# A hybrid attention and recurrence layer on eight cores: weight splits placed ten slabs ahead and behind the steps of the recurrence, and those steps placed by time

## The chip, the cores and the metric

The program runs on all 8 cores of one Trainium2 chip. Every core computes 64 of the 512 tokens' outputs and works on its own window of the sequence; nothing is exchanged. The time is that of the slowest core, in microseconds (us), taken on the device. A core has the engines PE (TensorE, matmul), DVE (VectorE), ACT (ScalarE), POOL (GpSimd) and SP (SyncE, which here only issues transfers), each with its own instruction stream that it works off in order; they wait for each other by semaphores.

## The reference, cut to what matters

One layer of width 2048 on 512 tokens in fp32. Two branches run in parallel, block-sparse attention with 8 heads and a gated linear recurrence (RG-LRU) with 8 blocks of 128 channels; both are merged by sigmoid gates.

```python
h = rms_norm(x, norm_g)
q, k, v, g_attn, xr, g_lru, m_attn, m_lru = split(h @ w_in)
ya = moba_attention(rms_norm(q), rms_norm(k), v) * silu(g_attn)
xr = causal_depthwise_conv(xr, conv_w, conv_b)               # 4 taps
r = sigmoid(xr_block @ w_r + b_r); i = sigmoid(xr_block @ w_i + b_i)
a = exp(-8 * r * softplus(-lam)); mult = sqrt(-expm1(2 log a))
h_t = a_t h_{t-1} + mult_t * i_t * xr_t                      # scan over tokens
yb = h * silu(g_lru)
merged = sigmoid(m_attn) * (ya @ w_up_attn) + sigmoid(m_lru) * (yb @ w_up_lru)
x = x + merged @ w_out
x = x + (p @ w_ple) * sigmoid(rms_norm(x) @ w_ple_gate + b)
```

The recurrence needs `xr` for every token up to the core's own, and attention needs `k` and the values of all of them; everything else is needed for the core's 64 tokens alone.

## The kernel before, in words

**Slabs.** All weights stream through SBUF once, as 268 slabs of 128 x 1024 fp32 (512 KB). `make_schedule` (L68) writes their order down, numbered w = 0 to 267. A *unit* is one output block of 128 columns over all 512 tokens (8 blocks of `xr`, then 8 of `k`), two slabs each. It is computed as three matmuls per 128 x 128 piece, of weights and activations that are each split into a high and a low part (L554 to L556); so a unit slab must be *split* before PE can use it. A *group* slab multiplies the own 64 tokens with 1024 columns by two fp32 matmuls straight from the stage (L564). Behind the units come the *rows* slabs (also split, L577 to L579) with *v* slabs (L590) between, and then group slabs to the end. Between the unit slabs lie three or four group slabs; `FILL_SLABS` of them are kept back for the place behind the last unit.

**The split.** `split_hi` on ACT (L726) rounds a slab to the high part, `split_lo` on DVE (L885) subtracts to get the low part, into one of three buffers. `SPLIT_FOR` (L117) says at which slab of the engines' loops the split of a later slab stands: five slabs ahead of its use, and in each turn ahead of the other steps of that slab number.

**Stages and transfers.** SP issues the loads in slab order (L455). A slab lands in one of 13 stages at first; more areas open as other buffers retire, and load w waits until the slab that lay in its place is used, or split. So load w + 13 follows the use of slab w. After the load of the first v slab SP waits for the last attention scores (`scored`, L461) and only then goes on.

**The chain.** Each of the 8 `xr` units starts a chain of steps that crosses all engines. `xr_take` (DVE): scale the bank and four taps of the convolution (L953, L962). `xc_split`: high part on ACT (L812), low part on POOL (L529), and the 128 x 256 gate weights rounded (L810) and split (L526). `gates` (PE, six matmuls, L670 to L672). `decay` (ACT): two sigmoids, an exp and a tanh (L818 to L826); POOL multiplies (L533). `lru_root`: two products on DVE (L967, L968), then a square root on ACT (L831). `scan`: a product and the scan on DVE (L973, L974), a copy on POOL (L536), and the next head's `decay` waits for that copy. `make_steps` (L191) puts each step at a slab number: `later(e, us)` counts slabs of an assumed duration on from the end e of the unit. Each engine walks the slab numbers in order and does there what belongs to it; PE does its steps right behind the slab's matmuls. A step that is not ready holds up everything behind it on its engine.

**The start.** x arrives in 8 pieces; ACT makes the high parts and squares, DVE the low parts (L893). The squares of each piece are added up in halves by POOL (L505) and DVE (L905); PE adds over the partitions (L656 to L660), and ACT and DVE make the inverse norm `rstd` (L777, L946), which the first `xr_take` needs. Only two square buffers exist, so ACT waits for the adds.

## Time and profile before

| what | value |
|---|---|
| three runs | 554.38, 555.99 and 586.83 us, median 555.99 |
| the profiled execution | 555.28 us, span of its slowest core (core 3) 553.7 us |
| spans of the 8 cores | 549.2 to 553.7 us, mean granted clock 0.963 to 0.974 |
| busy, share of span | PE 87%, DVE 33%, ACT 33%, POOL 10% |
| transfers | 148.14 MB, mean 268 GB/s |

The page cuts the span into 40 slices of 13.8 us and gives the busy tenths of each engine, the granted clock of PE (10ths of 2.4 GHz) and the share of the DMA engines. The trace behind it gives the instructions in order of time with the idle time ahead of them and who ended it (timeline), who waited for whom (waits), the costliest groups (lines), sums for chosen stretches (windows), and the chain of work that ended last. Idle time matters only on the engine, or the queue, that the end waits for in that stretch.

### The profile page before, as it was taken

What the parts mean: (1) busy time and instruction counts of PE and PEld (TensorE: products, weight loads), DVE (VectorE), ACT (ScalarE), POOL (GpSimd) and SP (SyncE); (2) the same over time, 40 slices, a digit from 0 to 9 for tenths busy, and PEclk for the clock granted to TensorE, in tenths of its full rate; (3) what the DMA queues carried; (4) which work ended last, traced back from release to release, by engine and by line L of the source; (5) the groups of instructions that cost most, each with busy time, mean ns of one, the idle gap of its engine ahead of it and who ended that gap; (6) DMA issues with size and microseconds to landing.
All of it is one profiled execution on the core that took longest, in us unless ns stands there. A gap on an engine that the chain in (4) does not pass through costs nothing.

```text
span 553.7 us, 6597 instructions; the slowest of 8 cores (549.2 to 553.7 us)
## 1 busy us (share of the span) xinstructions
PE 483.0 (87%) x2205; PEld 269.6 (49%) x2205; DVE 184.3 (33%) x206; ACT 181.5 (33%) x231; POOL 53.6 (10%) x81
## 2 busy tenths in 40 slices
PE   2949982989959899999999999979999999976674
PEld 1736642456535565565656565527777733311110
DVE  4896263246162543443154061071210010000001
ACT  4952454743525255315034132172222100011000
POOL 1464122020120111100000000000000000000000
PEclk9978986899989899999999999999999999999999
DMA  8995852569665686898868768899999999999994
GB/s 237 336 285 186 222 189 82 166 232 285 221 189 162 189 265 234 277 321 286 296 232 270 265 237 289 300 295 339 329 335 329 339 332 320 344 346 305 341 346 151
DMA packets 41952, 148.14 MB, mean 268 GB/s; under 512 B 4800, under 2 KB 5952, under 8 KB 41920
## 3 DMA queue, kind: packets, MB, share of 16 engines
q1 hardware_dynamic: 40912, 146.80, 80.6%
q10 hardware_dynamic: 1008, 0.92, 0.7%
q8 instruction: 19, 0.31, 0.3%
q14 instruction: 13, 0.11, 0.1%
HBM read 147.18 MB, written 0.52 MB: 267 GB/s over the span
## 4 chain that ended last, share of the span: by engine, by line
PE 53%; DMA 10%; ACT 10%; DVE 9%; issue 9%; SPq 5%; POOL 2%; ACTq 1%; DVEq 0%; POOLq 0%
PE bank L564 19%; PE bank L554 6%; PE bank L555 6%; PE bank L556 6%; SPq L455 5%; DMA late_stages<-w_slabs 4%; DMA stage<-w_slabs 3%; PE bank L577 3%; DVE xc L962 3%; PE bank L590 3%; PE bank L579 3%; PE bank L578 3%; DMA stage<-xT 2%; POOL parts L529 2%; ACT L825 1%
## 5 line engine op out<-in xcount | busy, mean ns | idle before, releaser
L554 PE MATMUL bank<-act,w_hl 128*128 128x512 f32 x256 | 106.4, 416 | 15.0 <-DVE act L893 14.8
L555 PE MATMUL bank<-act,w_hl 128*128 128x512 f32 x256 | 101.6, 397 | 0.0
L556 PE MATMUL bank<-act,w_hl 128*128 128x512 f32 x256 | 101.5, 396 | 0.0
L564 PE MATMUL bank<-stage,x_own 128*64 128x512 f32 x408 | 98.2, 617 | 0.0
L885 DVE TENSOR_TENSOR w_hl<-stage,w_hl 128x1024 fp32r<-128x1024 f32 x34 | 43.2, 1274 | 107.7 <-ACT w_hl L726 107.4
L554 PEld LDWEIGHTS bank<-act,w_hl 128*128 128x128 f32 x256 | 49.0, 191 | 50.2 <-issue 41.0
L556 PEld LDWEIGHTS bank<-act,w_hl 128*128 128x128 f32 x256 | 49.1, 192 | 10.9
L555 PEld LDWEIGHTS bank<-act,w_hl 128*128 128x128 f32 x256 | 49.3, 192 | 9.6 <-issue 0.5
L564 PEld LDWEIGHTS bank<-stage,x_own 128*64 128x64 f32 x408 | 27.2, 141 | 54.1 <-issue 54.1
L726 ACT CAST w_hl<-stage 128x1024 fp32r<-128x1024 f32 x34 | 35.1, 1035 | 2.0 <-DMA stage<-w_slabs 2.0
L670 PE MATMUL bank<-parts,wg_hi 128*128 128x512 f32 x16 | 8.5, 530 | 24.2 <-POOL parts L529 24.2
L836 ACT ACTIVATE k_area<-k_area 128x512 f32<-128x512 f32 x8 | 5.0, 630 | 74.7 <-DVE k_area L1046 74.7
L962 DVE SCALAR_TENSOR_TENSOR xc<-xr_pad,cols,xc 128x512 f32<-128x512 f32 x32 | 25.9, 809 | 3.9 <-DVE xr_pad L953 1.4
L873 ACT ACTIVATE px<-bank,cols 128x512 f32<-128x512 f32 x16 | 11.0, 687 | 48.1 <-PE bank L579 48.1
L577 PE MATMUL bank<-probsT_hi,w_hl 128*128 128x512 f32 x64 | 25.7, 402 | 0.0
L579 PE MATMUL bank<-probsT_hi,w_hl 128*128 128x512 f32 x64 | 25.0, 390 | 0.0
L578 PE MATMUL bank<-probsT_lo,w_hl 128*128 128x512 f32 x64 | 24.9, 390 | 0.0
L1046 DVE TENSOR_TENSOR k_area<-bank,rstd 128x512 f32<-128x512 f32 x8 | 5.5, 688 | 56.0 <-PE bank L556 56.0
L831 ACT ACT_TABLE_LOAD x8 | 10.3, 1283 | 23.2 <-DVE scratch L968 23.2
L670 PEld LDWEIGHTS bank<-parts,wg_hi 128*128 128x128 f32 x16 | 3.7, 229 | 29.2 <-issue 28.7
L818 ACT ACT_TABLE_LOAD x6 | 7.7, 1283 | 29.6 <-PE bank L672 26.9
L564 PE MATMUL bank<-stage,y_own 128*64 128x512 f32 x64 | 15.2, 595 | 0.8 <-ACT y_own L854 0.8
(204 smaller groups left out, 532.2 us busy)
## 6 DMA issues: line engine op xcount, KB each, us to landing
stage<-w_slabs SPq DMA_DIRECT2D x174, 512.0 KB, 7.1
late_stages<-w_slabs SPq DMA_DIRECT2D x29, 512.0 KB, 18.8
lru_stages<-w_slabs SPq DMA_DIRECT2D x21, 512.0 KB, 7.6
ring_stages<-w_slabs SPq DMA_DIRECT2D x12, 512.0 KB, 19.0
stage<-xT SPq DMA_DIRECT2D x8, 512.0 KB, 12.9
probs_stages<-w_slabs SPq DMA_DIRECT2D x8, 512.0 KB, 18.4
soft_stages<-w_slabs SPq DMA_DIRECT2D x6, 512.0 KB, 18.9
stage<-x_rows SPq DMA_DIRECT2D x4, 512.0 KB, 18.8
```

The source lines that it names most:

```text
L455: sy.dma_start(slot(i), src).then_inc(loaded[SLOT[i]], 16)
L554: pe.matmul(dst, hi, act[:, k, 0, :], start=k == 0, stop=False)
L555: pe.matmul(dst, hi, act[:, k, 1, :], start=False, stop=False)
L556: mm = pe.matmul(dst, lo, act[:, k, 0, :], start=False, stop=k == KC - 1)
L564: mm = pe.matmul(dst[a * OWN:(a + 1) * OWN, :], own, slab[:, a * SEQ:(a + 1) * SEQ], start=k == 0, stop=last)
L577: pe.matmul(dst, w_hi[:, split, part], probsT_hi[:, t, :], start=t == 0, stop=False)
L578: pe.matmul(dst, w_hi[:, split, part], probsT_lo[:, t, :], start=False, stop=False)
L579: mm = pe.matmul(dst, w_lo[:, split, part], probsT_hi[:, t, :], start=False, stop=t == TT - 1)
L590: mm = pe.matmul(v_acc[a * OWN:(a + 1) * OWN, i * P:(i + 1) * P], px[:, k % 4, i * P + a * OWN:i * P + (a + 1) * OWN], slab[:, h * P:(h + ...
L726: sc.copy(w_hi[:, at % SPLITS, :], slot(LOAD_OF["w", w])).then_inc(w_hi_ready, 1)
L885: dve.tensor_tensor(w_lo[:, at % SPLITS, :], slot(LOAD_OF["w", w]), w_hi[:, at % SPLITS, :].bitcast(F32), ALU.subtract).then_inc(w_split, 1)
L962: dve.scalar_tensor_tensor(out=xc, in0=xr_pad[:, k + 1:k + 1 + SEQ], scalar=tap, in1=xc, op0=ALU.mult, op1=ALU.add).then_inc(conv_done, 1)
```

## The change

- `SPLIT_LEAD` is 10 instead of 5, and the split now stands behind the other steps of its slab number, on ACT and DVE. The number of split buffers (3), the stages and their order of use stay.
- The chain's steps are placed by time. `CHAIN_US` gives each head a start, at least 14 us (by the assumed slab times) after the head before and not before its unit ends; `when(us)` turns it into a slab number. The square root on ACT becomes a step of its own, `lru_sqrt`, 2 us behind `lru_root`. Within one slab number steps are sorted by `ORDER`.
- The gate weights of head n + 1 are rounded and split within `decay` of head n (`wg_round` on ACT, `wg_rest` on POOL) instead of within `xc_split` of head n + 1.
- The squares go into eight places, so ACT no longer waits for a free one; DVE alone adds them, seven adds of 128 x 1024, four of them behind the last low part of x. The first split of the third and fourth unit slab comes earlier. PE's sum over the tokens (`rstd`) stands behind slab 3 instead of slab 2.
- The scan's result is copied by DVE instead of POOL.
- `FILL_SLABS` is 16 instead of 12: four group slabs move from between the units to behind the last unit. The number of slabs, matmuls and bytes is the same.

```diff
-SPLIT_LEAD = 5
+SPLIT_LEAD = 10
-FILL_SLABS = 12
+FILL_SLABS = 16
...
-YB_AT = later(LAST_LRU, 22)
-SOFT_AT = later(LAST_UNIT, 14)
+DONE_US = list(itertools.accumulate(SLAB_US[kind] for kind, n, s in SLABS))
+def when(us):
+    return next(w for w in range(NW) if DONE_US[w] >= us - 0.6)
+CHAIN_US = [DONE_US[3] + 7]
+for head in range(1, HEADS):
+    CHAIN_US.append(max(DONE_US[UNIT_END[head]], CHAIN_US[-1] + 14))
+YB_AT = when(CHAIN_US[-1] + 24)
+SOFT_AT = later(LAST_UNIT, 16)
...
+ORDER = ["xr_take", "xc_split", "gates", "decay", "lru_root", "lru_sqrt", "scan"]
...
-            if u == 0:
-                at(e, "rstd")
-                e = UNIT_END[1]
-            if u == 1:
-                e = later(e, 6)
-            at(e, "xr_take", u)
-            at(later(e, 3), "xc_split", u)
-            at(later(e, 9), "gates", u)
-            at(later(e, 10), "decay", u)
-            at(later(e, 13), "lru_root", u)
-            at(later(e, 16), "scan", u)
+            us = CHAIN_US[u]
+            at(when(us), "xr_take", u)
+            at(when(us + 4), "xc_split", u)
+            at(when(us + 9), "gates", u)
+            at(when(us + 10), "decay", u)
+            at(when(us + 16.5), "lru_root", u)
+            at(when(us + 18.5), "lru_sqrt", u)
+            at(when(us + 20), "scan", u)
...
-    last = later(LAST_UNIT, 12)
+    last = later(LAST_UNIT, 15)
...
@@ gpsimd
-            for i in range(XT_SLABS):
-                pool.wait_ge(x_squared, i + 1)
-                part = x_sq[:, i % 2, 0:SEQ]
...
-                    pool.tensor_tensor(x_ss, x_ss, part, ALU.add).then_inc(x_added, 1)
...
                     if name == "xc_split":
-                        pool.wait_ge(wg_hi_ready, n + 1)
-                        pool.tensor_tensor(wg_lo[:, :], w_gates[:, :], wg_hi[:, :].bitcast(F32), ALU.subtract)\
-                            .then_inc(wg_split, 1)
+                        if n == 0:
+                            wg_rest(0)
...
                     if name == "decay":
                         pool.wait_ge(i_ready, n + 1)
                         pool.tensor_tensor(i_s, i_s, xc2[:, n % 2, :], ALU.mult).then_inc(ix_ready, 1)
-                    if name == "scan":
-                        pool.wait_ge(scanned, n + 1)
-                        pool.tensor_copy(y_own[:, HEADS + n, :], r_s[:, OWN0:SEQ]).then_inc(h_kept, 1)
+                        if n + 1 < HEADS:
+                            wg_rest(n + 1)
@@ scalar
             def x_square(i):
-                if i >= 2:
-                    sc.wait_ge(x_added, i - 1)
-                    sc.wait_ge(x_added_odd, i - 1)
-                sc.activation(x_sq[:, i % 2, :], slot(LOAD_OF["x", i]), ACT.Square).then_inc(x_squared, 1)
+                src = slot(LOAD_OF["x", i]).rearrange("p (c n) -> p c n", c=PAIR)
+                sc.activation(sq_places[i], src, ACT.Square).then_inc(x_squared, 1)
+            def wg_round(n):
+                sc.wait_ge(gates_loaded, 16 * (n + 1))
+                sc.copy(wg_hi[:, :], w_gates[:, :]).then_inc(wg_hi_ready, 1)
...
             for w in range(len(STEPS)):
-                if w in SPLIT_FOR:
-                    split_hi(SPLIT_FOR[w])
                 for name, n in STEPS[w]:
...
+                        if n + 1 < HEADS:
+                            wg_round(n + 1)
                         if n + 2 < HEADS:
                             xc_bias(n + 2)
-                    if name == "lru_root":
+                    if name == "lru_sqrt":
                         sc.wait_ge(m2_ready, n + 1)
                         sc.activation(m_s, m_s, ACT.Sqrt, bias=tiny[:, :]).then_inc(m_ready, 1)
...
+                if w in SPLIT_FOR:
+                    split_hi(SPLIT_FOR[w])
@@ vector
             def x_add(i):
                 dve.wait_ge(x_squared, i + 1)
...
+                if i >= 2:
+                    dve.wait_ge(x_added, i - 1)
+                dve.tensor_tensor(sq_places[0], sq_places[0], sq_places[i], ALU.add).then_inc(x_added, 1)
...
                         dve.tensor_tensor_scan(r_s, a_s, i_s, 0.0, ALU.mult, ALU.add).then_inc(scanned, 1)
+                        dve.wait_ge(scanned, n + 1)
+                        dve.tensor_copy(y_own[:, HEADS + n, :], r_s[:, OWN0:SEQ]).then_inc(h_kept, 1)
```

By these tables the gates of the 8 heads stand behind slabs 8, 12, 17, 26, 36, 45, 54 and 64 before, and behind 12, 20, 25, 34, 39, 48, 54 and 62 in the change. The unit slabs from 16 on each move up by one to four places; the first slab of the last unit is slab 129 before and 125 in the change.

**DVE in the first 40 us.** `w_hl` is a split's low part, `act` the low part of x, `k_area` and `sq_slots` the sums of squares. Before:

```order
11 L905 TENSOR_TENSOR k_area<-k_area,x_sq 128x512
12 L885 TENSOR_TENSOR w_hl<-stage,w_hl 128x1024
13 L893 SCALAR_TENSOR_TENSOR act<-stage,cols,act 128x512 x2
14 L905 TENSOR_TENSOR k_area<-k_area,x_sq 128x512
15 L893 SCALAR_TENSOR_TENSOR act<-stage,cols,act 128x512 x2
16 L905 TENSOR_TENSOR k_area<-k_area,x_sq 128x512
17 L893 SCALAR_TENSOR_TENSOR act<-stage,cols,act 128x512 x2
18 L905 TENSOR_TENSOR k_area<-k_area,x_sq 128x512
19 L893 SCALAR_TENSOR_TENSOR act<-stage,cols,act 128x512 x2
```

In the change:

```order
10 L898 TENSOR_TENSOR w_hl<-stage,w_hl 128x1024
11 L906 SCALAR_TENSOR_TENSOR act<-stage,cols,act 128x512 x2
12 L915 TENSOR_TENSOR sq_slots<-sq_slots 128x1024
13 L898 TENSOR_TENSOR w_hl<-stage,w_hl 128x1024
14 L906 SCALAR_TENSOR_TENSOR act<-stage,cols,act 128x512 x2
15 L915 TENSOR_TENSOR sq_slots<-sq_slots 128x1024
16 L906 SCALAR_TENSOR_TENSOR act<-stage,cols,act 128x512 x4
17 L945 TENSOR_TENSOR x_own<-act 128x1024
18 L915 TENSOR_TENSOR sq_slots<-sq_slots,k_area 128x1024 x2
19 L915 TENSOR_TENSOR sq_slots<-sq_slots,ma 128x1024
20 L915 TENSOR_TENSOR sq_slots<-sq_slots,ml 128x1024
```

The last two low parts of x (the last four passes) now have no add between them, four wide adds stand behind, and a split has moved ahead.

**ACT around the second head's chain.** `parts` is the rounded convolution output, the first two `scratch<-bank` lines are a head's sigmoids, `scratch<-scratch,tiny` its square root. Before (head 0's decay, then head 1's `xc_split`, a split, head 0's root, head 1's decay, a split, head 1's root and only then head 2's `xc_split`):

```order
34 L812 CAST parts<-xc 128x512
35 L726 CAST w_hl<-stage 128x1024
36 L831 ACTIVATE scratch<-scratch,tiny 128x512
37 L818 ACTIVATE scratch<-bank,cols 128x512
38 L819 ACTIVATE scratch<-bank,cols 128x512
39 L822 DMA w_gates<-w_gates_in 128x256
40 L825 ACTIVATE scratch<-scratch,decay_neg 128x512
41 L826 ACTIVATE scratch<-scratch,decay_pos 128x512
42 L747 ACTIVATE xc<-valid,cols 128x512
43 L726 CAST w_hl<-stage 128x1024
44 L831 ACTIVATE scratch<-scratch,tiny 128x512
```

In the change:

```order
36 L734 CAST w_hl<-stage 128x1024
37 L821 CAST parts<-xc 128x512
38 L842 ACTIVATE scratch<-scratch,tiny 128x512
39 L734 CAST w_hl<-stage 128x1024
40 L827 ACTIVATE scratch<-bank,cols 128x512
41 L828 ACTIVATE scratch<-bank,cols 128x512
42 L831 DMA w_gates<-w_gates_in 128x256
43 L834 ACTIVATE scratch<-scratch,decay_neg 128x512
```

The split behind head 1's decay no longer stands between that decay and head 1's root; one split now stands ahead of head 1's decay, and it is of the slab ten numbers on.

## Rows read from the trace of the kernel before

**Rows 1.** The page: span, busy engines, and 40 slices of 13.8 us
```profile
span 553.7 us, 6597 instructions; the slowest of 8 cores (549.2 to 553.7 us)
...
PE 483.0 (87%) x2205; PEld 269.6 (49%) x2205; DVE 184.3 (33%) x206; ACT 181.5 (33%) x231; POOL 53.6 (10%) x81
...
PEclk9978986899989899999999999999999999999999
DMA  8995852569665686898868768899999999999994
```
**Rows 2.** Windows: stretch, busy of each engine, granted clock, DMA share, GB/s
```profile
80.00:100.00 20.00, 10.10 (x33) 6.12 (x33) 8.14 (x9) 11.07 (x15) 4.61 (x4) 0.67 0.32 116
...
300.00:320.00 20.00, 20.00 (x90) 11.54 (x88) 4.28 (x4) 3.71 (x5) 0.00 (x0) 1.00 0.77 257
...
420.00:440.00 20.00, 20.00 (x180) 15.89 (x180) 1.23 (x1) 4.37 (x6) 0.00 (x0) 1.00 1.00 339
```
**Rows 3.** Waits of PE over the whole span: total us, times, longest
```profile
PE bank L670 <- POOL parts L529: 24.2, 7, 9.9
PE bank L554 <- DVE act L893: 14.8, 4, 10.3
```
**Rows 4.** Timeline of PE: start, us, line, idle before and its end
```profile
34.71 0.47 PE L554 MATMUL bank<-act,w_hl 128*128 128x512 f32 x1 [2.36 <-DVE act L893]
...
94.56 0.76 PE L670 MATMUL bank<-parts,wg_hi 128*128 128x512 f32 x1 [9.90 <-POOL parts L529]
...
97.39 4.33 PE L564 MATMUL bank<-stage,x_own 128*64 128x512 f32 x12
...
221.98 2.37 PE L564 MATMUL bank<-stage,x_own 128*64 128x512 f32 x10
```
**Rows 5.** Chain that ended last, the four group slabs behind slab 73: start, us, what
```profile
231.30 3.58 PE bank L564 x16
```
**Rows 6.** Groups by line and form: count, busy us, mean ns, idle before
```profile
L885 DVE TENSOR_TENSOR w_hl<-stage,w_hl 128x1024 fp32r<-128x1024 f32 x34 | 43.2, 1274 | 107.7 <-ACT w_hl L726 107.4 <-issue 0.2
L726 ACT CAST w_hl<-stage 128x1024 fp32r<-128x1024 f32 x34 | 35.1, 1035 | 2.0 <-DMA stage<-w_slabs 2.0
...
L962 DVE SCALAR_TENSOR_TENSOR xc<-xr_pad,cols,xc 128x512 f32<-128x512 f32 x32 | 25.9, 809 | 3.9 <-DVE xr_pad L953 1.4
...
L529 POOL TENSOR_TENSOR parts<-xc,parts 128x512 fp32r<-128x512 f32 x8 | 11.5, 1434 | 19.9 <-ACT parts L812 19.9
...
L825 ACT ACT_TABLE_LOAD x8 | 10.3, 1283 | 0.1
...
L974 DVE TENSOR_TENSOR_SCAN scratch<-scratch 128x512 f32<-128x512 f32 x8 | 10.1, 1266 | 0.8
...
L818 ACT ACTIVATE scratch<-bank,cols 128x512 f32<-128x512 f32 x8 | 5.5, 688 | 0.7 <-PE bank L672 0.6
```
**Rows 7.** Timelines of DVE and POOL in the start
```profile
27.48 1.77 DVE L905 TENSOR_TENSOR k_area<-k_area,x_sq 128x512 f32<-128x512 f32 x1
...
34.49 0.68 DVE L905 TENSOR_TENSOR k_area<-k_area,x_sq 128x512 f32<-128x512 f32 x1
...
27.22 1.48 POOL L505 TENSOR_TENSOR k_area<-k_area,x_sq 128x512 f32<-128x512 f32 x1 [0.87 <-ACT x_sq L741]
```
**Rows 8.** Timelines of SP's queue (issues) and of PE's last slab
```profile
344.20 2.76 SPq L455 DMA_DIRECT2D late_stages<-w_slabs  x5
...
358.63 0.33 SPq L462 DMA_DIRECT2D x<-x_own_in  x1
...
546.81 1.08 PE L564 MATMUL bank<-stage,x1g 128*64 128x512 f32 x4 [0.18 <-DMA stage<-w_slabs]
```
**Rows 9.** The loads: issue to landing from 60 to 200 us, and by place (median)
```profile
DMA to landing us min/median/max: 3.6/6.2/10.3
...
stage<-w_slabs SPq DMA_DIRECT2D x174, 512.0 KB, 7.1
late_stages<-w_slabs SPq DMA_DIRECT2D x29, 512.0 KB, 18.8
```

More of the change, by code:

```diff
@@ L117 @@
 SPLIT_FOR = {max(SPLIT_SLABS[i - SPLITS], SPLIT_SLABS[i] - SPLIT_LEAD): SPLIT_SLABS[i]
-             for i in range(SPLITS + 1, len(SPLIT_SLABS))}
+             for i in range(4, len(SPLIT_SLABS))}
 XT_SLABS = KC // PAIR
@@ L177, in at @@
         steps[w].append((name, arg))
+    at(3, "rstd")
     for u, (kind, h) in enumerate(UNITS):
@@ L223, in make_steps @@
     for i in range(len(steps)):
-        steps[i].sort(key=lambda step: step[0] == "take")
+        steps[i].sort(key=lambda step: ORDER.index(step[0]) if step[0] in ORDER else len(ORDER) + (step[0] == "take"))
     return steps
@@ L286, in layer @@
             wg_lo = area.enter_context(nc.sbuf_tensor("wg_lo", [P, 2 * P], F32R))
-        with nc.sbuf_tensor("x_sq", [P, 2, SLAB], F32) as x_sq:
+        with nc.sbuf_tensor("sq_slots", [P, 4, SLAB], F32) as sq_slots:
             pass
@@ L332, in layer @@
         ple = ml
+        sq_places = [sq_slots[:, i, :].rearrange("p (c n) -> p c n", c=PAIR) for i in range(4)] + [kT, k_sq, ma[:, :, :], ml[:, :, :]]
         y_own = sb("y_own", [P, 2 * HEADS, OWN])
@@ L651, in _ @@
                     if name == "rstd":
-                        pe.wait_ge(x_added, XT_SLABS)
-                        pe.wait_ge(x_added_odd, XT_SLABS)
+                        pe.wait_ge(x_added, XT_SLABS - 1)
                         for a in range(2):
                             out_col = bank[4][a * OWN:(a + 1) * OWN, 0:1]
-                            pe.matmul(out_col, x_ss[:, OWN0:SEQ], ones[:, 0:1], start=True, stop=False)
-                            mm = pe.matmul(out_col, x_ss_odd[:, OWN0:SEQ], ones[:, 0:1], start=False, stop=True)
+                            for c in range(PAIR):
+                                mm = pe.matmul(out_col, sq_places[0][:, c, OWN0:SEQ], ones[:, 0:1],
+                                               start=c == 0, stop=c == PAIR - 1)
                         mm.then_inc(tok_summed, 1)
-                        pe.matmul(kb_i[:, :], ones[:, :], x_ss, start=True, stop=False)
-                        pe.matmul(kb_i[:, :], ones[:, :], x_ss_odd, start=False, stop=True).then_inc(ss_ready, 1)
+                        for c in range(PAIR):
+                            mm = pe.matmul(pk_r[:, :], ones[:, :], sq_places[0][:, c, :], start=c == 0, stop=c == PAIR - 1)
+                        mm.then_inc(ss_ready, 1)
                     if name == "gates":
@@ L776, in _ @@
                         sc.wait_ge(ss_ready, 1)
-                        sc.activation(rstd[:, :], kb_i[:, :], ACT.Sqrt, scale=1.0 / DM, bias=eps[:, :]).then_inc(rms_ready, 1)
+                        sc.activation(rstd[:, :], pk_r[:, :], ACT.Sqrt, scale=1.0 / DM, bias=eps[:, :]).then_inc(rms_ready, 1)
                     if name == "take":
@@ L899, in x_add @@
                 dve.wait_ge(x_squared, i + 1)
-                part = x_sq[:, i % 2, SEQ:2 * SEQ]
-                if i == 0:
-                    dve.tensor_copy(x_ss_odd, part).then_inc(x_added_odd, 1)
-                else:
-                    dve.wait_ge(x_added_odd, i)
-                    dve.tensor_tensor(x_ss_odd, x_ss_odd, part, ALU.add).then_inc(x_added_odd, 1)
+                if i >= 2:
+                    dve.wait_ge(x_added, i - 1)
+                dve.tensor_tensor(sq_places[0], sq_places[0], sq_places[i], ALU.add).then_inc(x_added, 1)
             steps = [0]
@@ L934, in _ @@
                               act[:, :, 1, OWN0:SEQ].bitcast(F32), ALU.add).then_inc(x_own_ready, 1)
-            split_lo(3)
-            x_add(XT_SLABS - 2)
-            x_add(XT_SLABS - 1)
+            for i in range(4, XT_SLABS):
+                x_add(i)
             for w in range(len(STEPS)):
-                if w in SPLIT_FOR:
-                    split_lo(SPLIT_FOR[w])
                 for name, n in STEPS[w]:
```

32 lines of the change are left out of this document (18 added, 14 removed).

## The prediction

> **What bounds the kernel now.** I read the page first, then the sums by stretch, then PE's waits and timeline, and last SP's queue. The page says PE is busy 87% of the span, but the two rows of slices cut the run in two: up to about slice 16 (220 us) the granted clock is below 9 in many slices and the DMA share moves between 3 and 9, and from slice 25 on (345 us) the DMA row stands at 9 to the end [rows 1]. The stretches say the same: at 80 to 100 us PE is busy half the time at 0.67 of its clock and DMA at 0.32; at 300 to 320 PE is full with DMA at 0.77; at 420 to 440 both are full, and DMA brings 339 GB/s [rows 2]. So there are three stages: the chain's (to slab 68, 222 us), PE's own (to slab 129, 344 us), and the DMA's (to the end).
>
> In the first stage the chain makes PE wait. 24.2 us of waits stand at the gates, seven times, for POOL's low part of the convolution, and the longest is 9.9 us [rows 3]. Behind that one the three group slabs take 4.33 us, where four take 3.58 later [rows 4, 5]: PE had idled, and the clock it was granted fell to the lower level (the stretch's 0.67). Waits for x cost 14.8 us, of which 10.3 is the first load [rows 3]; the last of them ends at 34.71 [rows 4].
>
> What PE's work costs in stage one I price in stage two, where nothing waits. Four groups take 3.58 us, 0.895 each [rows 5]. From slab 69 at 221.98 [rows 4] four groups and a unit slab stand until 231.30, 9.32 us less 3.58 and less 0.07 of overlap: a unit slab is 5.67 us, one of its 24 matmuls 0.24, and a head's gates, six such matmuls, 1.4. Slabs 69 to 129 are 13 units, 48 groups and three score steps of about 1.7: 73.7 + 43.0 + 5.1 = 121.8 us, and the trace takes 122.1, until SP's queue gets the last unit's first half at 344.1 [rows 8]. The prices hold.
>
> **Stage one, the sum.** From 34.7 us to 222.0 PE does the last six matmuls of slab 2 (1.4), 15 unit slabs (85.1), 51 groups (45.6), eight gates (11.4), two turns (1.2) and the sum of squares (about 2): 146.7 us of work in 187.3. So 40.6 us are lost there: 24.2 at the gates, 3.3 for the adds ahead of the sum over tokens, and some 13 at the low clock. In the change slabs 3 to 68 are again 15 units and 51 groups, so the same 146.7.
>
> - *The start.* The last pieces of x pass DVE among adds that meet POOL's: one took 1.77 us while POOL's ran 27.22 to 28.70, and 0.68 alone [rows 7]. With POOL out, and no add between the last two pieces, the walk over DVE from 20 us on is three splits or adds of 1.22 and passes of 0.7, and x is ready near 31.2: 3.5 us gained (bounds: nothing, and 5). The four wide adds then end near 37.5, under slab 3's 5.67 us, so the 3.3 us wait goes. Late next is a load: the split of slab 12 now stands ahead of ACT's root in the norm, and it is the 21st load; 11.4 MB are 34 us at 339 GB/s [rows 2], some 40 us by my estimate with the start's latency. So `rstd` is ready at about 48.5, no sooner than before. Slabs 4 to 12 cover that: PE reaches the first gates near 59, and they are ready at 56.
> - *The chain's own length.* From `xr_take` to the gates: a scaling (0.69), four taps of 0.81, a rounding (0.65), POOL's 1.43 [rows 6], about 6.5 us with the gaps, where the plan allows 9. From gates to the next head's decay: two table loads of 1.28 and four passes of 0.69, two products, another table load and root, product, scan of 1.27 and copy [rows 6]: 5.4 + 1.5 + 2.0 + 2.0 + 0.4 = 11.3 us. The gates stand behind slabs 12 to 62; between them lie 11 units, 39 groups and seven gates, 107.2 us, 15.3 a head. So each head has 4 us to spare. Before, head 1's root stood behind a split and head 2's rounding behind that root, which is how 9.9 us came about.
> - *Splits at ten slabs.* A split is 1.04 us on ACT and 1.27 on DVE [rows 6], off PE's path now that it is done a unit or two ahead; count and buffers stay. But load w + 10 takes the place of slab w - 3. For every second unit three group slabs (2.7 us) lie between that slab's use and the split, while the load takes 6.2 us in this stage, 3.6 at the least and 10.3 at the most [rows 9]. So ACT stands 3.5 us in each of seven splits, DVE behind it, and with them the steps behind: head 3's `xr_take` stands behind slab 39's split. Against 4 us of slack that leaves PE waits of 0 to 2.2 us at five of the gates; walking all eight heads through I get 5 us. Bounds: 0 with 3.6 us loads, and 7 x (10.3 - 2.7 - 4) = 25 with the longest. I take 5, as the 6.2 is the median, and 5 more for gaps at the start and a clock that is low for a few slabs.
> - *Gate weights, copy on DVE.* Moved passes of 0.4 and 0.9 us fall into decay, behind which ACT waits for DVE anyhow; without that cover they cost each head 0.5. The transfer of the gate weights is issued at the sigmoids as before. The copy adds 0.2 to DVE and saves a hop.
>
> Stage one ends at 31.2 + 146.7 + 10 = 187.9 instead of 222.0: **34 us gained**.
>
> **Downstream.** Stage two is PE's alone, so it keeps the gain. It reaches the last unit with four groups less, 3.6 us sooner. There the DMA stage begins: eight areas open at 344.20, SP then waits until 358.63 for the last scores, and the last slab runs at 546.81 [rows 8]. The queue has 122 slabs and 1 MB beside them to bring; a slab at 339 GB/s is 1.55 us [rows 2]. In the change it has four more, +6.2, but 12 rather than 8 of them (18.6 us, not 12.4) bridge the 14.4 us to the scores, which come at the same distance; that gap of 2 us goes. Sum 6.2 - 3.6 - 2.0 = +0.6. The four groups behind the last unit also cover the fourth turn of the probabilities; PE is not the bound there, so nothing. The slack of the queue towards PE in the rows stage stays within 1 us, as both are about 4 us later. If stage one were quicker still, the bytes would be next: 150 slabs by 306 us are 257 GB/s, below the 339.
>
> Net 33.4 us: 555.28 - 33.4 = 521.9 us on the profiled execution's scale, which lies 0.7 below the median of 555.99. I say **522 us**.
>
> A table load stands in the trace with 1.28 us and 0.1 of idle time before all eight together [rows 6]; the recurrence above counts three of them, 3.9 us. The Trainium skill (ScalarE: Activation LUTs, What ACT_TABLE_LOAD costs) gives 1283 ns for the load and some 1380 ns of draining beside it, 2.66 us a switch. By that rule three switches would add 4.1 us to each head's 11.3; the trace agrees with the load and shows no drain.
>
> **The rivals.**
>
> - *Half the waits stay.* DVE works in order: `xr_take` behind a split's low part that waits for ACT, which waits for a load. If each head loses 2.5 us more than in my walk, PE waits 20 us more: 542. For it: five of eight heads have under 1 us to spare in the walk. Against: the loads come singly where PE is slow and then take less than the median. Chance 0.16.
> - *The placing does not do what it says.* `when` counts neither the gates' 1.4 us nor any wait, so the steps could still meet PE unready. Then the 24.2 us of gates [rows 3] stay and only the start's and part of the clock's are gained: about 549. The walk speaks against it. Chance 0.06.
> - *A table switch costs the chain more than its load* (about 15.4 us a head against 15.3): all seven stands of ACT of 3.5 us reach PE, 24 instead of 5: 541. It is the mechanism of the rule above; the eight loads with 0.1 us before them speak against. Chance 0.02.
> - *Slower: ACT stands behind loads.* Where the queue is full a load takes 18.8 us [rows 9]. If ten-slab splits met such loads, seven of them would each cost PE (x - 6.7) us; from x = 14 that is 51 us, more than the 34 gained and 11 beside: 567, and at 18.8 some 600. Against: the share in this stage is 0.3 to 0.8 and would rise to about 0.75, as in stage two, and PE waited for no load there. Chance 0.04.
>
> **The numbers.** My forecast has 0.72; with it goes a spread of 514 (no PE waits, 5 at the start) to 534 (12 us more than the walk; from the 25 the most likely half). Adding part of the first rival up to 538 leaves about 2 in 10 out. A measurement of this kernel tells 2%, 11 us, from no change: faster beyond 545 has 0.72 + 0.16 + 0.02, less a bit for the first rival's upper end, 0.89; within 2%, 0.07; slower 0.04.
>
> **What the changed profile would show.** The gates' waits for POOL down from 24.2 to about 5 us, none over 3; a granted clock of 1.00 from 60 us on; the last wait for x ending near 31; slab 68 used near 188 us and the last unit's first half near 306; ACT idle 20 to 25 us in all before its split, for loads of `w_slabs`, where it was 2.0 [rows 6]; the DMA row at 9 from 306 us to the end, and 207 us from there to the last slab. Wrong if PE still waits over 15 us at the gates, if splits make PE wait, or if the last stage is longer by more than 3 us, so that the gain is given back.

## The result, and the profile after

| | before | the change |
|---|---|---|
| runs | 10 | 10 |
| median (range) | 555.59 us (554.03 to 586.83) | 528.23 us (524.93 to 530.99) |
| the profiled execution | 555.28 us | 528.15 us |
| its spans over the 8 cores | 549.2 to 553.7 us | 513.9 to 526.6 us |

The ratio is 0.951, 95% interval 0.948 to 0.953: 27 us faster. The forecast was 522 us (514 to 538). The direction and the range held; 6 us of the gain forecast did not come. In some executions, 586.83 us of before among them, some cores show a lower granted clock and the time is longer; ratios and comparisons here are among the others.

The page of the changed kernel, slowest core (core 4), which answers to [rows 1]:

```profile
span 526.6 us, 6561 instructions; the slowest of 8 cores (513.9 to 526.6 us)
...
PE 476.1 (90%) x2205; PEld 266.2 (51%) x2205; DVE 187.1 (36%) x213; ACT 185.1 (35%) x233; POOL 47.5 (9%) x65
...
PEclk9999999998999899999999999999999999999999
...
DMA  8999887974875579987668689999999999999993
```

The clock row has two slices below 9, not seven, and the DMA row is at 9 from the 25th slice to the last but one; before it was from the 27th on. What no step of the prediction had foreseen is in the first line: the cores now differ by 12.7 us, where they differed by 4.5, and the time is the slowest core's.

Sums by stretch, of before and then of the change, cut at the same events: x ready, slab 68 used, the last unit's first half loaded. Columns as in [rows 2]. Of before:

```profile
35.00:222.00 187.00, 159.54 (x640) 95.32 (x638) 85.58 (x99) 87.74 (x111) 39.07 (x56) 0.90 0.64 205
222.00:344.00 122.00, 122.00 (x529) 71.87 (x528) 42.66 (x42) 35.41 (x42) 2.08 (x4) 1.00 0.80 274
```

Of the change:

```profile
31.00:192.00 161.00, 151.19 (x638) 91.89 (x638) 94.84 (x108) 91.78 (x114) 32.64 (x27) 0.98 0.76 243
192.00:311.00 119.00, 119.00 (x516) 70.90 (x514) 41.06 (x41) 32.95 (x39) 0.00 (x0) 1.00 0.80 272
```

With the same matmuls, the first stage lasts 26 us less. PE is idle 9.8 us in it instead of 27.5, and busy 8.3 us less because its granted clock is 0.98 instead of 0.90. The second stage is full of PE in both, 3 us shorter for the four group slabs that moved out. Against the slowest core of before: slab 68 is used 30.0 us sooner, the second stage gives 3.4 more, and the last stage takes 6.5 us back (209.1 us from the load below to the last slab, 202.6 before [rows 8]): 26.9 of the 27.1 us between the spans.

Timelines of the change, SP's queue and then PE's last slab:

```profile
310.72 4.45 SPq L467 DMA_DIRECT2D late_stages<-w_slabs  x8
...
325.16 0.33 SPq L474 DMA_DIRECT2D x<-x_own_in  x1
```

```profile
519.78 1.08 PE L570 MATMUL bank<-lru_stages,x1g 128*64 128x512 f32 x4 [0.17 <-DMA lru_stages<-w_slabs]
```

The scores come 14.4 us behind the last unit's first load, exactly as far as before.

PE's waits in the change, and ACT's for loads (total us, times, longest):

```profile
PE bank L560 <- DVE act L906: 11.4, 3, 10.1
PE bank L678 <- POOL parts L536: 9.7, 5, 3.8
```

```profile
ACT w_hl L734 <- DMA stage<-w_slabs: 22.0, 10, 6.7
...
ACT w_hl L734 <- DMA lru_stages<-w_slabs: 4.5, 1, 4.5
```

The gates' waits fell from 24.2 [rows 3] to 9.7 us, not to 5, and one is over 3. On the other cores they are 4.1 to 10.1. ACT stands 22.0 us for loads into the first stages, as forecast, on this core (11.0 to 29.9 over the cores), and 4.5 us more for one into another area. Both numbers fit the forecast's story, that ACT behind loads makes the waits at the gates. But over the cores they do not go together: core 3 has 23.3 us of load waits and 4.6 at the gates, core 4 22.0 and 9.7. That is what the experiments are about.

The trace of the slowest core already holds a hint. Timelines of ACT and of DVE around head 3's `xr_take`, which begins with the scaling L962:

```profile
99.61 0.40 ACT L751 CAST wg_hi<-w_gates 128x256 fp32r<-128x256 f32 x1 [2.32 <-DMA w_gates<-w_gates_in]
...
100.55 1.03 ACT L734 CAST w_hl<-stage 128x1024 fp32r<-128x1024 f32 x1
```

```profile
101.68 1.23 DVE L898 TENSOR_TENSOR w_hl<-stage,w_hl 128x1024 fp32r<-128x1024 f32 x1 [9.67 <-ACT w_hl L734]
102.82 0.68 DVE L962 TENSOR_TENSOR xr_pad<-bank,rstd 128x512 f32<-128x512 f32 x1
```

DVE stands 9.67 us for the high part of slab 39. No load of `w_slabs` is in that: ACT had head 2's `decay` ahead of the split and stood 2.32 us for the next gate weights at its end. Head 3's take stands behind it, and the waits of 1.79 and 3.81 us at the gates of heads 3 and 4 follow.

### The profile page after: what moved, and what is told of

Its sections match the earlier page's. It is cut to its first block, busy times and chain, and to the rows that moved or that the text cites. A ratio compares the mean times of both kernels' runs of the same rounds, so it can differ in the third digit from the quotient of the medians.

```text
span 526.6 us, 6561 instructions; the slowest of 8 cores (513.9 to 526.6 us)
## 1 busy us (share of the span) xinstructions
PE 476.1 (90%) x2205; PEld 266.2 (51%) x2205; DVE 187.1 (36%) x213; ACT 185.1 (35%) x233; POOL 47.5 (9%) x65
## 4 chain that ended last, share of the span: by engine, by line
PE 49%; DMA 19%; SPq 14%; ACT 6%; DVE 5%; issue 5%; POOL 1%; DVEq 0%; ACTq 0%; POOLq 0%
PE bank L570 16%; SPq L467 14%; DMA stage<-w_slabs 8%; PE bank L560 7%; PE bank L561 6%; PE bank L562 6%; DMA w_gates<-w_gates_in 5%; DMA lru_stages<-w_slabs 3%; PE bank L583 3%; PE bank L585 3%; PE bank L584 3%; PE bank L596 3%; DMA stage<-xT 2%; DVE xc L971 1%; ACT w_hl L734 1%
## 5 line engine op out<-in xcount | busy, mean ns | idle before, releaser
L570 PE MATMUL bank<-stage,x_own 128*64 128x512 f32 x396 | 94.9, 615 | 0.0
L898 DVE TENSOR_TENSOR w_hl<-stage,w_hl 128x1024 fp32r<-128x1024 f32 x34 | 41.9, 1235 | 69.9 <-ACT w_hl L734 69.9
L734 ACT CAST w_hl<-stage 128x1024 fp32r<-128x1024 f32 x34 | 35.3, 1040 | 34.9 <-DMA stage<-w_slabs 22.0
L971 DVE SCALAR_TENSOR_TENSOR xc<-xr_pad,cols,xc 128x512 f32<-128x512 f32 x32 | 27.7, 867 | 3.9 <-DVE xr_pad L962 1.4
L536 POOL TENSOR_TENSOR parts<-xc,parts 128x512 fp32r<-128x512 f32 x8 | 13.1, 1637 | 36.7 <-ACT parts L821 36.7
L827 ACT ACT_TABLE_LOAD x8 | 10.3, 1283 | 16.9 <-PE bank L680 8.7
L540 POOL TENSOR_TENSOR scratch<-scratch,xc 128x512 f32<-128x512 f32 x8 | 11.2, 1396 | 54.9 <-ACT scratch L828 54.9
L583 PEld LDWEIGHTS bank<-probsT_hi,w_hl 128*128 128x128 f32 x64 | 12.0, 188 | 7.9 <-issue 5.7
L678 PE MATMUL bank<-parts,wg_hi 128*128 128x512 f32 x16 | 6.9, 432 | 9.8 <-POOL parts L536 9.7
```

Of the source, the lines that this page charges most:

```text
L570: mm = pe.matmul(dst[a * OWN:(a + 1) * OWN, :], own, slab[:, a * SEQ:(a + 1) * SEQ], start=k == 0, stop=last)
L583: pe.matmul(dst, w_hi[:, split, part], probsT_hi[:, t, :], start=t == 0, stop=False)
L734: sc.copy(w_hi[:, at % SPLITS, :], slot(LOAD_OF["w", w])).then_inc(w_hi_ready, 1)
L898: dve.tensor_tensor(w_lo[:, at % SPLITS, :], slot(LOAD_OF["w", w]), w_hi[:, at % SPLITS, :].bitcast(F32), ALU.subtract).then_inc(w_split, 1)
L971: dve.scalar_tensor_tensor(out=xc, in0=xr_pad[:, k + 1:k + 1 + SEQ], scalar=tap, in1=xc, op0=ALU.mult, op1=ALU.add).then_inc(conv_done, 1)
```

## The experiments

Each kernel was timed beside the kernel before. Two theories of what is left at the gates stood first. **L, the loads:** with a lead of ten slabs a split's load is issued only three slabs or so before it; ACT stands for it, DVE behind ACT, and the next head's `xr_take` behind that. A shorter lead then lowers the waits at the gates. **S, splits in time:** a shorter lead makes the splits themselves come late, and PE waits for them. A third, **O, the order**, came out of the second run. The texts written before the runs also name P, that the places of the chain's steps made the gain, and C, that the waits are the chain's own length and order.

| kernel | ratio to before (95%) | waits at the gates |
|---|---|---|
| the change again | 0.949 (0.945 to 0.952) | 10.3 |
| lead of 8 slabs | 0.968 (0.964 to 0.972) | 16.5 |
| lead of 5 slabs | 0.969 (0.966 to 0.972) | none |
| 12 fill slabs | 0.971 (0.967 to 0.974) | 13.9 |
| before, with the start only | 0.989 (0.987 to 0.991) | 26.9 |
| before, with a lead of 10 only | 1.017 (1.013 to 1.020) | 27.6 |
| the change, chain at the old places | 1.013 (1.011 to 1.016) | 34.7 |
| the change, splits ahead of steps | 0.975 (0.973 to 0.977) | 20.6 |
| lead of 8, two splits moved | 0.948 (0.945 to 0.951) | 9.9 |
| gate weights not early | 0.946 (0.944 to 0.949) | 8.3 |
| lead of 10, four splits moved | 0.936 (0.934 to 0.939) | 2.2 |
| 12 fill slabs, two splits and q moved | no ratio | 15.6 |

The waits are those of each profile's slowest core.

**The change again, and the lead.**

```diff
-SPLIT_LEAD = 10
+SPLIT_LEAD = 8      # the other run: 5
```

> The changed kernel itself, beside the variants on one chip. Both theories: 528 us (0.951 of the kernel before), slowest core's gates waits near 10 us, ACT's waits for w_slabs loads 11 to 30 us by core.

> SPLIT_LEAD 8 instead of 10, all else as in the change. Theory L (what is left of the gates' waits comes from loads that ACT stands behind: load w+10 follows the use of slab w-3, load w+8 that of slab w-5, which in most turns has a unit slab behind it): ACT's waits for w_slabs fall from 11 to 30 us by core to under 8, the spread of the cores (513.9 to 526.6) closes to under 5 us, time about 519. Rival C (the waits are the chain's own length and order on DVE and ACT): loads waits fall but the time stays within 2 us of 528.

> SPLIT_LEAD 5 as before, all else as in the change, so the splits still stand behind the steps. Theory P (the placing of the chain's steps made the gain, the lead is not needed): no waits of ACT for loads, PE waits at unit slabs for their split at most 5 us in all, time 519 to 525. Rival S (a lead of ten is what takes the splits out of the chain's way): splits that stand right ahead of their use and behind a decay of 5.4 us make PE wait 2 us or more at most of the 15 unit slabs of the first stage, time 545 or more.

The repeat gave 530.2 us. A lead of 8 gave 540.7 us. ACT's load waits did fall, to 10 to 17 us over the cores and not under 8, but the gates' waits rose, so L fails by its own sign. PE's and ACT's waits of this kernel:

```profile
PE bank L678 <- POOL parts L536: 16.5, 4, 9.8
```

```profile
ACT w_hl L734 <- DMA stage<-w_slabs: 14.6, 5, 4.4
```

One wait is 9.77 us. Its way back in the timelines of PE, DVE and ACT of the same kernel, latest first (core 4):

```profile
167.65 0.77 PE L678 MATMUL bank<-parts,wg_hi 128*128 128x512 f32 x1 [9.77 <-POOL parts L536]
```

```profile
150.43 0.75 DVE L1051 TENSOR_SCALAR q_own<-bank,qk_gain 128x512 f32<-128x512 f32 x1
159.54 1.23 DVE L898 TENSOR_TENSOR w_hl<-stage,w_hl 128x1024 fp32r<-128x1024 f32 x1 [8.37 <-ACT w_hl L734]
160.69 0.68 DVE L962 TENSOR_TENSOR xr_pad<-bank,rstd 128x512 f32<-128x512 f32 x1
```

```profile
150.53 1.28 ACT L827 ACT_TABLE_LOAD   x1 [3.64 <-DVE y_own L985]
...
155.03 0.71 ACT L835 ACTIVATE scratch<-scratch,decay_pos 128x512 f32<-128x512 f32 x1
157.48 0.40 ACT L751 CAST wg_hi<-w_gates 128x256 fp32r<-128x256 f32 x1 [1.74 <-DMA w_gates<-w_gates_in]
157.79 0.72 ACT L757 ACTIVATE xc<-valid,cols 128x512 f32<-128x512 f32 x1
158.41 1.03 ACT L734 CAST w_hl<-stage 128x1024 fp32r<-128x1024 f32 x1
```

DVE has nothing to wait for in its own next step, the scaling of head 6 (L962). But a split's low part (L898) stands ahead of it; its high part on ACT (L734) stands behind all of head 5's `decay`; and `decay` began only when the scan of head 4 had been copied (`y_own`). So DVE stands idle 8.37 us. No load of `w_slabs` is in it, but 1.74 us of waiting for gate weights are. By the tables, this is the split at slab 49, between `decay` of head 5 at 48 and `xr_take` of head 6 at 50; the split at 13, between head 0's `decay` at 12 and head 1's `xr_take` at 15, makes a wait of 4.23. With the lead of ten no split stands in those two places (they are at 11, 15, 47 and 52); it has two of the kind elsewhere, at 29 (shown above, between head 2's `decay` at 26 and head 3's take at 30) and at 56, ahead of head 7's take. That is theory **O: a split between one head's `decay` on ACT and the next head's `xr_take` on DVE ties the new head to the recurrence of the old one.** It need not cost PE anything: with the lead of 8 a third such split stands at 26, and PE does not wait at head 3's gates; the head there had time to spare.

A lead of 5 gave 541.2 us, with no wait at the gates, and this in its place:

```profile
PE bank L560 <- DVE w_hl L898: 16.4, 5, 6.9
```

The number is neither theory's, the kind is S's: the slab that is split at 34, behind head 3's `decay` there, is used at 39, and PE reached it first. The next longest, 4.75 us, is for slab 53, split at 48, behind head 5's `decay`. So here the same kind of place makes the unit late instead of the head. Each lead puts the splits at other places in the order.

**The fill slabs.**

```diff
-FILL_SLABS = 16
+FILL_SLABS = 12
```

> FILL_SLABS 12 as before, all else as in the change. My sum has the four moved group slabs at +0.6 us, so the time is 528 within 2 us, with the last unit's first half used 3.6 us later and the last stage 4 us shorter. Rival: the earlier scores are worth more, as SP's queue waits for them, and the fourth turn's 2.9 us wait of PE is back: 531 to 534.

542.6 us: 12 us slower than the change. Of that nothing is in the last stage, which takes 204 us here, 5 less than in the change on its slowest core, where the sum had 4. It begins late, at 321.7 to 330.0 us over the cores, where the change's begins at 300.3 to 313.2; only 3.6 us of that are the four group slabs themselves. PE's waits on core 6:

```profile
PE bank L678 <- POOL parts L536: 13.9, 4, 6.2
PE bank L611 <- DVE tok L1017: 6.8, 1, 6.8
```

With four group slabs more between the units the slab numbers of units and splits shift against the chain: the split of slab 59 stands at 49, again between head 5's `decay` and head 6's take, and the taking of q's bank and the split of slab 54 stand at 43 and 44, in the way of the chain and of each other, and PE waits for q's turn (`tok`), which it does not in the change. What I had priced at +0.6 us, as bytes and bridge, costs 12 when it is taken back; how much of that is the places is tried at the end of this section.

**The parts alone.** Before with only the new start (squares, adds, the two early splits); before with only `SPLIT_LEAD = 10`, splits ahead of the steps as they were; and the whole change with the chain's steps back at their old rule:

```diff
-            us = CHAIN_US[u]
-            at(when(us), "xr_take", u)
...
-            at(when(us + 20), "scan", u)
+            if u == 1:
+                e = later(e, 6)
+            at(e, "xr_take", u)
...
+            at(later(e, 16), "scan", u)
```

> The kernel before with the start of the change alone: squares in eight places and added by DVE alone, the sum over the tokens behind slab 3, splits of slabs 4 and 5 of the list taken from the table. Chain steps, lead 5, splits ahead of the steps, gate weights, POOL's copy and 12 fill slabs as before. My terms: x is ready 3.5 us sooner and the 3.3 us wait and part of the low clock there go, but the norm is not ready sooner, and the gates' 24 us stay behind it: 549 to 552. Rival: as the chain is paced from the norm (its first take of the bank), the start gives nothing: 555.

> The kernel before with SPLIT_LEAD 10 alone: splits stand ten slabs ahead, still ahead of the other steps of their slab number. Theory P (the places of the chain's steps made the gain): within 5 us of 555.6, the gates' waits stay above 18 us. Rival S (the lead made it): gates' waits fall under 12 us and the time to 540 or less. A third way: ACT stands behind loads ahead of the steps and it is slower, 560.

> The change, but with the chain's steps back at the slab numbers that the old rule gives (lru_sqrt in lru_root's slab, old order within a slab). Theory P: the gates' waits of 20 us or more come back, time 545 to 550. Rival S (lead and splits behind the steps are enough): 530 or less.

The start alone is worth 6.4 us (551.5 against 558.0 beside it), as the step said; the gates' waits stay:

```profile
PE bank L681 <- POOL parts L538: 26.9, 8, 11.5
```

The lead alone costs 9 us: the third way that was written down, with ACT standing 37.6 us for loads ahead of the steps on the slowest core (2.0 before) and the gates' waits at 27.6. All without the new places is 1.3% slower than before: 565.4 us, 15 to 20 above what I expected. PE's waits, and the two longest (core 3):

```profile
PE bank L681 <- POOL parts L539: 34.7, 7, 11.0
```

```profile
62.59 0.76 PE L681 MATMUL bank<-parts,wg_hi 128*128 128x512 f32 x1 [10.99 <-POOL parts L539]
95.73 0.76 PE L681 MATMUL bank<-parts,wg_hi 128*128 128x512 f32 x1 [10.54 <-POOL parts L539]
```

The first is head 0's: its gates stand behind slab 8 there, PE comes at about 51.6, and the inverse norm is late since the split of slab 12 stands ahead of it on ACT and waits for its load until 47.5:

```profile
47.53 1.05 ACT L737 CAST w_hl<-stage 128x1024 fp32r<-128x1024 f32 x1 [6.31 <-DMA stage<-w_slabs]
```

The second is head 2's, which was 9.90 before [rows 4]. The change has head 0's gates behind slab 12. So the earlier splits are paid for by the places, and with them the places carry the change: 0.064 of the time lies between this kernel and the change (1.013 against 0.949), about 36 us. The new places on the kernel before, with its lead and order, were not run, so what they bring alone is not shown.

**The order within a slab number.** Splits moved ahead of the steps again, on ACT and DVE, the lead kept at 10:

```diff
             for w in range(len(STEPS)):
+                if w in SPLIT_FOR:
+                    split_hi(SPLIT_FOR[w])
                 for name, n in STEPS[w]:
...
-                if w in SPLIT_FOR:
-                    split_hi(SPLIT_FOR[w])
```

> The change, but each split stands ahead of the other steps of its slab number on ACT and DVE, as before; lead 10. Theory L: ACT stands behind the same loads, but now the steps of that slab number wait too, so the gates' waits grow from 10 to 15 to 20 us and the time to 533 to 540. Rival C: no difference, 528, as the steps of a slab with a split are few.

546.3 us, with

```profile
PE bank L678 <- POOL parts L536: 20.6, 5, 7.6
```

The waits are of the size that was written down for this, the time is above what L gives. So about 15 us (0.975 against 0.949) lie in the order of a split and the chain's steps at the same slab number; up to slab 68 there are six slabs where ACT or DVE has both. It fits O: the takes of heads 1 and 5 (slabs 15 and 43) now stand behind a split, and PE waits 3.4 and 5.2 us at their gates, where it did not in the change.

**Theory O by itself.** Of the splits that stand between a `decay` and a take, the two that make PE wait are moved behind the take (the one at 26 stays); lead 8, loads, count and buffers stay:

```diff
+MOVED = {13: 15, 49: 50}
+SPLIT_FOR = {MOVED.get(w, w): s for w, s in SPLIT_FOR.items()}
```

> The variant with lead 8 (540.7 us), with two splits of 33 moved behind a take of the bank: that of slab 21 from slab 13 to 15 (behind head 1's xr_take) and that of slab 57 from 49 to 50 (behind head 6's). In the trace of lead 8 DVE stands idle 8.4 us there: its low part waits for ACT's high part, which stands behind a decay of 5.4 us and a wait for the gate weights, and xr_take stands behind it on DVE. Theory O (what decides is whether a split lies between a decay and the next take): the gates' waits of 4.2 and 9.8 us at heads 1 and 6 go, and the time falls by 9 to 14 us, to 527 to 532. Rival L (a lead of 8 as such is worse, or the waits come from the chain's length): at most 3 us less, 538 or more.

529.7 us instead of 540.7: two splits, later by two slabs and by one, are worth 11 us, with ACT's load waits as they were (14.9 us on the slowest core, 14.6 before the move). The wait at head 1's gates is gone. In the timeline of DVE on core 4 the place of before comes out like this:

```profile
143.65 0.75 DVE L1055 TENSOR_SCALAR q_own<-bank,qk_gain 128x512 f32<-128x512 f32 x1
144.31 0.68 DVE L966 TENSOR_TENSOR xr_pad<-bank,rstd 128x512 f32<-128x512 f32 x1
...
152.81 1.22 DVE L902 TENSOR_TENSOR w_hl<-stage,w_hl 128x1024 fp32r<-128x1024 f32 x1 [3.48 <-ACT w_hl L738]
```

The scaling of head 6 now runs 0.66 us behind q's, where 10.3 us lay between them, and the split behind it waits at no one's cost but 3.48 us of DVE's. O is shown for these two places. PE's wait at head 6 is still 4.36 us on this core: the rounding of the convolution on ACT stands behind `decay` as well.

**Gate weights not early.** `wg_round` and `wg_rest` back in `xc_split` of their own head.

> The change, but the gate weights of heads 1 to 7 are rounded and split within xc_split again, as before. Theory: ACT no longer stands up to 2.4 us at the end of decay for their transfer, but 0.4 us of ACT and 0.9 us of POOL come back into the way from the convolution to the gates, at the heads that have nothing to spare: 528 to 532. Rival: ACT's wait for the transfer cost more than it brought: 523 to 526.

528.8 us, ratio 0.946 against 0.949 for the change, with intervals that overlap: no difference is shown. The edit is not free, though. In the change ACT stands at the end of `decay` for the next gate weights, 4.8 us in all on core 4, 5.5 and 5.9 on cores 5 and 6, 1.7 on core 1 and under 0.6 on the others; those four cores wait 7.3 to 10.1 us at the gates, the others 4.1 to 5.8. With the edit taken back ACT does not stand there, and no wait at the gates is over 3 us.

**A version by O.** Lead 10, four splits moved behind the step that they stood ahead of: that of slab 12 behind the inverse norm, that of 16 behind head 0's take, that of 39 behind head 3's take and rounding, that of 66 behind head 7's take.

```diff
+MOVED = {2: 3, 6: 7, 29: 31, 56: 57}
+SPLIT_FOR = {MOVED.get(w, w): s for w, s in SPLIT_FOR.items()}
```

> The change (lead 10) with four splits moved by the rule of theory O: that of slab 12 behind the norm (slab 3 instead of 2; ACT had stood 6.7 us there for the load, ahead of the norm's root), that of slab 16 behind head 0's xr_take (7 instead of 6), that of slab 39 behind head 2's scan (31 instead of 29, no longer ahead of head 3's xr_take) and that of slab 66 behind head 7's xr_take (57 instead of 56). Theory O: the norm is ready 3 to 5 us sooner, the waits at gates 0, 3, 4 and 7 fall from 10 to about 3 us on the slow cores: 519 to 524. Rival: the waits are set by the distance from decay to decay (table loads, scan, the copy) and stay: 527 or more.

523.0 us (522.6 to 524.3), ratio 0.936: faster than both kernels. By the tables no split is left between a `decay` and the next take. Waits of PE and of ACT on the slowest core:

```profile
PE bank L682 <- POOL parts L540: 2.2, 2, 1.3
```

```profile
ACT w_hl L738 <- DMA stage<-w_slabs: 35.0, 10, 6.1
```

ACT's waits for loads rose, from 22.0 to 35.0 (25 to 38 over the cores), and PE's at the gates fell to 2.0 to 4.8 on all cores. That is the clearest answer to L: ACT may stand for a load as long as it likes where nothing of the chain stands behind it. The spans are 514.5 to 521.2 us: most of the spread between cores has gone too.

**The fill slabs by O.** Twelve fill slabs again, with the splits of 54 and 59 and the taking of q moved behind the takes, and q's turn two slabs later.

> The variant with 12 fill slabs (0.9707 of the kernel before), with what stands on DVE between a decay and the next take moved behind that take: the split of slab 54 and the taking of the q group from slabs 44 and 43 to 45 (behind head 5's xr_take), the split of slab 59 from 49 to 50 (behind head 6's), and q's turn from slab 47 to 49. Theory O (the 12 us that 12 fill slabs cost were the place of the splits, not the four group slabs): the gates' waits of 6.2 us at head 6 and the 6.4 us at q's turn go, the slowest core's last stage starts near 313 instead of 330, the last stage stays at 204 us, and the ratio falls to 0.945 to 0.953, that of the change. Rival: four group slabs less behind the last unit cost as such (earlier scores, cover of the fourth turn): 0.965 or more.

Inconclusive in its size, with two runs of each that can be compared: 533.4 and 534.0 us, those of before beside them 557.3 and 558.0. Against the 542.6 of the run with 12 fill slabs that is 8 to 9 of 12 us back, between what O and the rival had. The wait for q's turn is gone, but for 0.3 and 0.5 us on two cores; the gates' are not:

```profile
PE bank L682 <- POOL parts L540: 15.6, 4, 8.6
```

8.6 us of those are at head 4, and on the way back from them ACT stands at the end of head 3's `decay`, ahead of a split and of head 4's rounding:

```profile
124.92 0.40 ACT L755 CAST wg_hi<-w_gates 128x256 fp32r<-128x256 f32 x1 [3.56 <-DMA w_gates<-w_gates_in]
```

The two cores where ACT waits longest for gate weights here (9.6 and 9.1 us) are the two that wait longest at the gates (14.8 and 15.6). So the gate weights have a part in it; that they make all of the last 3 to 4 us is not shown.

## Why the prediction was right, and where not

- **Three stages, PE's waits in the first.** Held. Second stage 118.7 us by PE's own work, where 122.1 less 3.6 was said; DMA at 9 from there on. No wait took the place of the gates'. One reading was off by a slice: in the DMA row of before the slice at 345 us is still an 8, SP waiting for the scores, and the nines begin behind it [rows 1]; the sum does not use it.
- **The start.** Held, from 3.5 us sooner for x and 3.3 without the adds' wait; alone it measured 6.4. Slab 3 ends near where the sum had it, 31.2 + 1.4 + 5.7 = 38.3, and PE goes to the sum of squares without a wait:

```profile
37.65 0.41 PE L663 MATMUL bank<-ones,sq_slots 128*64 128x1 f32 x8
```

- **Late next: the load of slab 12.** The right thing was named; it was mis-sized. The split ran 3 us later than the 40 that I had estimated, and ACT stood for it:

```profile
43.30 1.05 ACT L734 CAST w_hl<-stage 128x1024 fp32r<-128x1024 f32 x1 [6.66 <-DMA stage<-w_slabs]
```

  Head 0's gates, said to be ready 3 us ahead of PE, made it wait 1.40. The tuned version, with this split behind the norm, has no wait there.
- **"I get 5 us" at the gates, and 5 beside.** This is the step that failed, in size and in part of its cause. The first stage lost about 14 us on the slowest core, not 10, so slab 68 was used at 192.0, not 187.9: 9.7 us at the gates instead of 5, and 4.4 beside them, near the 5 that was taken. Most of the 4.4 is low clock, where the forecast had 1.00 from 60 us on. Behind the wait of 3.81 us the granted clock fell from 1.00 to 0.69 for 4 us, and behind one of 2.29 at 178.61 to 0.76; the two stretches of 8 us cost some 3.4 us by their clocks:

```profile
124.47 0.47 PE L678 MATMUL bank<-parts,wg_hi 128*128 128x512 f32 x1 [3.81 <-POOL parts L536]
```

```profile
118.00:124.00 6.00, 2.66 (x12) 1.88 (x10) 4.55 (x5) 4.81 (x8) 2.29 (x2) 1.00 0.75 237
124.00:128.00 4.00, 3.53 (x10) 1.72 (x12) 3.01 (x5) 1.44 (x2) 0.22 (x1) 0.69 0.00 1
```

  The walk was of one core with median loads. Over the eight cores the waits at the gates go from 4.1 to 10.1, and loads land 3.1 to 12.6 us after issue; the slowest core sets the time. Why a given core is the slow one was not tried.
- **The cause in that step.** "ACT stands 3.5 us in each of seven splits, DVE behind it, and with them the steps behind" has the last link right and the first wrong as the measure of it, save at head 0. ACT's 20 to 25 us for loads were forecast well (22.0, with the other area 26.5) and do not set PE's waits: 14.6 us of them go with 16.5 at the gates, 35.0 with 2.2. What sets them is which split stands ahead of a chain step, and what that split's ACT half stands behind: on the slowest core the 9.67 us that DVE stood ahead of head 3's take hold a `decay` and gate weights, and no load. The walk did see that this take stands behind slab 39's split, but gave the load as the reason. So that the sum came within 4.1 us of the measured first stage is in part luck: a term of the right order stood for another cause. The lengths of the walk (6.5 us to the gates, 11.3 on) were of use only with that order.
- **The last stage.** 207 us was said, 209.1 came on this core, 203.7 to 209.6 over the cores. The twelve loads and the 14.4 us to the scores came as said (eight late and four others in the rows of the queue). The 2.1 us above the sum are less than what cores differ by, and no run says what they are.
- **The fill slabs at +0.6.** About right for that stage, wrong for the edit: taken back, it costs 12 us, of which 8 to 9 returned when splits and q were moved. I had treated it as an edit with a price of its own.
- **Gate weights and copy at nothing.** Held in the time for the gate weights (0.946 against 0.949), but not in the trace: the term has no wait for their transfer at the end of `decay`, and ACT stood there for up to 2.5 us at a time, 4.8 in all on the slowest core. The copy was not tried alone.
- **The rivals.** *Half the waits stay* (542) is what leads of 8 and 5, 12 fill slabs and splits first each gave (541 to 546), though not by its mechanism, a load that ACT waits for. *The placing does not do what it says* fell, with 9.7 us at the gates where it had 24.2. *Slower: behind loads* needed loads of 14 us; the longest from 60 to 200 us took 10.2 on the slowest core and 12.6 on any. *A table switch costs more than its load* fell: in the timeline of ACT an activation stands 0.02 us behind the load.

```profile
129.46 1.28 ACT L834 ACT_TABLE_LOAD   x1
130.76 0.72 ACT L834 ACTIVATE scratch<-scratch,decay_neg 128x512 f32<-128x512 f32 x1
```

  The Trainium skill (ScalarE: Activation LUTs, What ACT_TABLE_LOAD costs) adds about 1380 ns of draining to the load's 1283; in this kernel the 1283 is there and no gap behind it holds the rest.

The 6 us in all: 4.1 of the first stage, 2.1 of the last.

## What to carry to other kernels

Where two engines share a piece of work that is done ahead of time (a high part on one, a low part on the next), its place among the steps of a critical chain can count for more than how far ahead it is: put it behind the next step of the chain on each engine, and not between the end of one link and the start of the next, where that start has no time to spare. Read PE's waits link by link and follow the longest back over the engines' queues; the sum of another engine's idle time says little. And when a constant shifts slab numbers (a lead, a number of fill slabs), it is not one edit with one price but a new order, to be read anew.

## What the runs showed of the hardware

Some instructions take longer in the change than before. POOL's low part of the convolution takes 1637 ns in the change, where it took 1434 [rows 6], and a DVE tap 867 instead of 809; the low parts of x, no longer beside POOL's adds, went from 948 to 744 ns. Groups of the change:

```profile
L971 DVE SCALAR_TENSOR_TENSOR xc<-xr_pad,cols,xc 128x512 f32<-128x512 f32 x32 | 27.7, 867 | 3.9 <-DVE xr_pad L962 1.4
...
L536 POOL TENSOR_TENSOR parts<-xc,parts 128x512 fp32r<-128x512 f32 x8 | 13.1, 1637 | 36.7 <-ACT parts L821 36.7
...
L906 DVE SCALAR_TENSOR_TENSOR act<-stage,cols,act 128x512 fp32r<-128x512 f32 x16 | 11.2, 744 | 2.8 <-ACT act L742 2.8
```

By the Trainium skill (SBUF — State Buffer, Who interferes with whom) a DVE instruction with two inputs in SBUF contends with a GpSimd instruction that reads SBUF. These rows agree; they are means, so how much of each is contention they do not tell. One pair is closer to it: on core 4 the four taps of head 3, with POOL idle, took 3.32 us, and those of head 4, with POOL's product of 1.29 us beside them, 4.43.

The second surprise is the spread over the cores: one program, the same data sizes, and 12.7 us between the cores of the change, 6.7 when four splits are placed better.
